# Layer 1 takes its query tiles in the order 8, 0, 9, 1, 10, 2, ... 15, 7

**Profile.** How to read it: one execution, slowest core, us unless ns; L and a number is a source line. 1 busy time by engine, 2 the same in 40 slices (tenths; PEclk the granted TensorE clock), 3 DMA queues, 4 the chain that set the end, 5 groups by cost and what they waited for, 6 DMA issues and landing times.

```text
span 3620.6 us, 85780 instructions; the slowest of 8 cores (3591.2 to 3620.6 us)
## 1 busy us (share of the span) xinstructions
PE 2724.7 (75%) x23352; PEld 1526.2 (42%) x23352; DVE 2303.5 (64%) x3911; ACT 1914.0 (53%) x4059; POOL 2218.6 (61%) x2938
## 2 busy tenths in 40 slices
PE   4888888887777777757788888886966667677757
PEld 2555555543333333323455555555533333233323
DVE  5555555444788888785555555553557787677884
ACT  4676777743445555442466666666344444444540
POOL 6555555413888888884455545552268887788881
PEclk9999999997888888858999999998978887678858
DMA  6312211146676776768522222221777677766756
GB/s 153 63 37 48 42 39 39 32 146 135 127 134 127 138 130 133 132 118 229 151 49 46 45 41 42 46 49 22 225 128 126 119 133 128 117 119 119 138 103 204
DMA packets 904362, 375.56 MB, mean 104 GB/s; under 512 B 713488, under 2 KB 877968, under 8 KB 903904
## 3 DMA queue, kind: packets, MB, share of 16 engines
q1 hardware_dynamic: 791136, 277.67, 35.6%
q0 software_dynamic: 103488, 58.72, 12.7%
q10 hardware_dynamic: 9280, 33.69, 2.4%
HBM read 171.25 MB, written 101.06 MB: 75 GB/s over the span
## 4 chain that ended last, share of the span: by engine, by line
PE 34%; DVE 14%; issue 13%; DMA 12%; POOL 11%; SPq 9%; ACT 6%; DVEq 1%; ACTq 0%; POOLq 0%
DMA sb_work<-sb_work 9%; PE ps L454 9%; DVE sb_work L1098 7%; POOL sb_work L1307 7%; SPq L1433 6%; PE ps L593 6%; PE ps L425 5%; PE ps L560 4%; DVE sb_work L1067 2%; PE ps L512 2%; PE ps L506 2%; ACT sb_work L828 2%; PE ps L671 2%; PE ps L647 2%; ACT ps L857 1%
## 5 line engine op out<-in xcount | busy, mean ns | idle before, releaser
L1307 POOL TENSOR_TENSOR sb_work<-sb_work 128x896 bf16<-128x896 f32 (+9 forms) x816 | 1124.3, 1388 | 289.7 <-DMA sb_work<-sb_work 163.6
L1098 DVE TENSOR_TENSOR_SCAN sb_work<-ps,sb_cf 128x640 f32<-128x640 f32 (+8 forms) x528 | 805.7, 1565 | 300.9 <-ACT ps L857 211.8
L857 ACT ACTIVATE ps<-ps 128x896 f32<-128x896 f32 (+9 forms) x816 | 607.1, 758 | 646.3 <-PE ps L647 643.3
L828 ACT ACTIVATE sb_work<-ps,sb_cf 128x512 bf16<-128x512 f32 (+1 forms) x1024 | 661.6, 664 | 226.1 <-PE ps L560 219.6
L454 PE MATMUL ps<-sb_wi,sb_hT 128*128 128x512 bf16 (+1 forms) x2112 | 642.8, 395 | 28.4 <-DVE sb_qk L988 24.9
L1098 DVE TENSOR_TENSOR_SCAN sb_work<-ps,sb_work,sb_cf 128x640 f32<-128x640 f32 (+5 forms) x288 | 521.5, 1852 | 87.1 <-ACT ps L857 76.2
L647 PE MATMUL ps<-sb_kT,sb_q 64*128 64x512 bf16 (+3 forms) x1392 | 385.8, 391 | 198.9 <-DVE sb_work L1098 180.3
L593 PE MATMUL ps<-sb_Vb,sb_work 128*128 128x129 bf16 x4352 | 467.8, 227 | 83.1 <-ACT sb_work L828 53.2
L593 PEld LDWEIGHTS ps<-sb_Vb,sb_work 128*128 128x128 bf16 x4352 | 327.0, 101 | 398.4 <-issue 256.8
L560 PE MATMUL ps<-sb_q,sb_kT 128*128 128x128 bf16 x4352 | 449.9, 226 | 0.0
L671 PE MATMUL ps<-sb_work,sb_Vb 128*64 128x128 bf16 x4368 | 237.0, 252 | 279.5 <-DMA sb_work<-sb_work 275.4
(11 more groups left out here) (96 smaller groups left out, 3418.0 us busy)
## 6 DMA issues: line engine op xcount, KB each, us to landing
sb_work<-xp SPq DMA_DIRECT2D x64, 512.0 KB, 5.9
sb_wi<-win POOLq DMA_DIRECT2D x32, 1024.0 KB, 10.5
k0p<-sb_stg SPq DMA_DIRECT2D x128, 128.0 KB, 1.9
v0p<-sb_stg SPq DMA_DIRECT2D x128, 128.0 KB, 2.1
x1p<-sb_work ACTq DMA_DIRECT2D x32, 512.0 KB, 3.7
k1p<-sb_stg SPq DMA_DIRECT2D x128, 128.0 KB, 2.0
v1p<-sb_stg SPq DMA_DIRECT2D x128, 128.0 KB, 2.0
sb_work<-x1p SPq DMA_DIRECT2D x32, 512.0 KB, 6.1
```

The lines of the kernel that those rows point to most:

```text
L828: ins = act.activation(out=o_, in_=i_, func=AF.Exp, bias=cf[:, F_BT + g * 16 + x["d"]:F_BT + g * 16 + x["d"] + 1])
L857: act.activation(out=z, in_=z, func=AF.Sigmoid, scale=-0.125).then_inc(sem["act_sg"], 1)
L1098: dve.tensor_tensor_scan(out=WW[:nq, h, cc:cc + wd][:, ::-1], data0=z[:, ::-1], data1=m_, initial=1.0 if x["first"] else WW[:nq, h, cc + w ...
L1307: pool.tensor_tensor(out=a16[n % NA][:nq, 0:wd], in0=WW[:nq, h, cc + 1:cc + wd + 1], in1=WW[:nq, h, cc:cc + wd], op=ALU.subtract).then_inc ...
```

**Timings so far.**

- median of 3 runs: 3619.16 us (3617.8 to 3620.89)
- profiled execution: 3622.35 us
- its span on the slowest core: 3620.6 us (cores: 3591.2 to 3620.6)
- TensorE matmul busy: 2724.7 us, 75%
- VectorE (DVE) busy: 2303.5 us, 64%
- GpSimd (POOL) busy: 2218.6 us, 61%
- ScalarE (ACT) busy: 1914.0 us, 53%

**Computes.**

```python
def stick_breaking_core(q, k, v, q_pos, k_pos):
    z = jnp.einsum('bqhd,bkhd->bhqk', q.astype(jnp.float32), k.astype(jnp.float32)) * (DH_B ** -0.5)
    before = k_pos[None, :] < q_pos[:, None]
    log_beta = jax.nn.log_sigmoid(z)
    log_keep = jnp.where(before, log_beta - z, 0.0)
    log_keep_after = lax.cumsum(log_keep, axis=3, reverse=True) - log_keep
    a = jnp.where(before, jnp.exp(log_beta + log_keep_after), 0.0)
    return jnp.einsum('bhqk,bkhd->bqhd', a, v.astype(jnp.float32))

def sweep_query_blocks(core, q, k, v):          # Q_BLOCK = 128
    for i in range(seq // Q_BLOCK):
        lo, hi = i * Q_BLOCK, (i + 1) * Q_BLOCK
        outs.append(core(q[:, lo:hi], k[:, :hi], v[:, :hi], ...))
    ...

    y = (o.reshape(b, s, D_B).astype(x.dtype) * jax.nn.silu(gate)) @ w_out
```

**Change tried.** The order of the tiles becomes 8, 0, 9, 1, 10, 2, 11, 3, 12, 4, 13, 5, 14, 6, 15, 7 for every head pair, and the products of all tiles end at W_TOP. The one-time-per-pair memset at W_MID is gone. Four consecutive tiles (8, 0, 9, 1 and so on: a "quad") share the output bank in PSUM and are copied, gated and stored as one, as tiles 0 to 3 were before. The helper `behind1`, which is unchanged, finds for every scan the last earlier unit of the same head whose columns of WW it overwrites; the scan waits for the subtraction of that unit. The widths of the units, their number and the arithmetic stay as they were. The projections are placed by the same rule, which now sees another sequence of costs.

```diff
--- before.py
+++ after.py
@@ -91,7 +91,8 @@
 BK_S0, BK_AV0, BK_T0, BK_P0 = 0, 2, 5, 6
 BK_Z1, BK_AV1, BK_P1 = 0, 6, 7
 NZ, NA, LAG = 3, 4, 4
-W_TOP, W_MID = TW, 1032
+W_TOP = TW
+ORDER1 = [8 * y + 2 * b + x for b in range(4) for x in range(2) for y in (1, 0)]
 
 
 def tiles(si):
@@ -123,18 +124,19 @@
 def units1(si):
 
     out = []
-    for i in range(16):
+    for i in ORDER1:
         nk = i + 1
-        top = W_MID if i < 8 and i % 2 else W_TOP
         parts = [(0, nk)] if nk <= 8 else [(nk // 2, nk), (0, nk // 2)]
         for c, (k0, k1) in enumerate(parts):
             for h in range(2):
-                out.append(dict(i=i, h=h, nq=128, j0=k0 * 128, wd=(k1 - k0) * 128, cc=top - (nk - k0) * 128, first=c == 0,
-                                last=k0 == 0, own=True, diag=c == 0, mid=top == W_MID))
+                out.append(dict(i=i, h=h, nq=128, j0=k0 * 128, wd=(k1 - k0) * 128, cc=W_TOP - (nk - k0) * 128, first=c == 0,
+                                last=k0 == 0, own=True, diag=c == 0, quad=(i % 8) // 2, at=i % 2 + 2 * (i // 8),
+                                opens=i % 2 == 0 and i >= 8 and c == 0, closes=i % 2 == 1 and i < 8))
     if si:
         for j0, wd, own in ((PAST, TS, True), (1024, 1024, False), (0, 1024, False)):
             for h in range(2):
-                out.append(dict(i=16, h=h, nq=TS, j0=j0, wd=wd, cc=j0, first=own, last=j0 == 0, own=own, diag=own, mid=False))
+                out.append(dict(i=16, h=h, nq=TS, j0=j0, wd=wd, cc=j0, first=own, last=j0 == 0, own=own, diag=own, quad=4, at=0,
+                                opens=own, closes=j0 == 0))
     return out
 
 
@@ -150,6 +152,13 @@
                 break
         out.append(found)
     return out
+
+
+def quad1(row, q):
+
+    if q == 4:
+        return row[:, S:TW]
+    return row[:, 0:S].rearrange("p (y b x) -> p b y x", y=2, b=4)[:, q]
 
 
 def blocks(si):
@@ -632,12 +641,14 @@
             def scores1(ph, si, n, us):
                 g, x = n // len(us), us[n % len(us)]
                 w = ph * NG + g
-                s_, bi = w % 2, x["i"] // 4
+                s_ = w % 2
                 if n >= NZ:
                     pe.wait_ge(sem["dve_sc"], C("dve_sc", (ph, n - NZ)))
-                if x["first"] and x["h"] == 0 and x["i"] % 4 == 0:
-                    pe.wait_ge(sem["act_pq"], C("act_pq", (w, bi, 0)))
-                    pe.wait_ge(sem["d_kT%d" % (bi % 2)], C("d_kT%d" % (bi % 2), (w, bi)))
+                if x["opens"] and x["h"] == 0:
+                    top = {8: 2, 10: 2, 12: 3, 14: 3, 16: 4}[x["i"]]
+                    pe.wait_ge(sem["act_pq"], C("act_pq", (w, top, 0)))
+                    for bi in (top - 1, top):
+                        pe.wait_ge(sem["d_kT%d" % (bi % 2)], C("d_kT%d" % (bi % 2), (w, bi)))
                 if not x["own"] and x["j0"] == 1024 and x["h"] == 0:
                     pe.wait_ge(sem["d_kTc"], C("d_kTc", w))
                 keys = kT[s_] if x["own"] else kTc
@@ -653,10 +664,10 @@
                 g, x = n // len(us), us[n % len(us)]
                 w = ph * NG + g
                 s_, nq, kw, i = w % 2, x["nq"], min(128, x["wd"]), x["i"]
-                b = g * len(blocks(si)) + i // 4
-                if x["first"] and i % 4 == 0 and b:
+                b = g * len(blocks(si)) + x["quad"]
+                if x["opens"] and b:
                     pe.wait_ge(sem["act_oS"], C("act_oS", (ph, b - 1)))
-                if x["first"] and i % 2 == 0:
+                if x["opens"]:
                     pe.wait_ge(sem["pool_V"], C("pool_V", (w, i // 4, i % 4 if i < 16 else 0)))
                 if not x["own"] and x["j0"] == 1024:
                     pe.wait_ge(sem["d_vc"], C("d_vc", w))
@@ -668,7 +679,7 @@
                     for h in range(2):
                         r0, r1 = h * 64, (h + 1) * 64
                         V = Vb[s_][:kw, kt, r0:r1] if x["own"] else Vc[:, kt, r0:r1]
-                        ins = pe.matmul(PS[r0:r1, BK_AV1, (i % 4) * 128:(i % 4) * 128 + nq], V, aT[(n + h) % NA][:kw, k, 0:nq],
+                        ins = pe.matmul(PS[r0:r1, BK_AV1, x["at"] * 128:x["at"] * 128 + nq], V, aT[(n + h) % NA][:kw, k, 0:nq],
                                         start=x["first"] and k == 0, stop=x["last"] and k == nk - 1, skip_group_check=True)
                 ins.then_inc(sem["pe_av"], 1)
                 C.up("pe_av", (ph, n))
@@ -874,9 +885,9 @@
                     n = i - LAG - 1
                     if 0 <= n < NR:
                         g, x = n // len(us), us[n % len(us)]
-                        if x["h"] == 0 and x["last"] and (x["i"] % 4 == 3 or x["i"] == 16):
-                            b = g * len(blocks(si)) + x["i"] // 4
-                            nt = blocks(si)[x["i"] // 4][2]
+                        if x["h"] == 0 and x["closes"]:
+                            b = g * len(blocks(si)) + x["quad"]
+                            nt = blocks(si)[x["quad"]][2]
                             act.wait_ge(sem["pe_av"], C("pe_av", (ph, n)))
                             if b >= 2:
                                 act.wait_ge(sem["pool_oT"], C("pool_oT", (ph, b - 2)))
@@ -1297,11 +1308,6 @@
                         g, x = n // L, us[n % L]
                         nq, wd, cc, h = x["nq"], x["wd"], x["cc"], x["h"]
                         pool.wait_ge(sem["dve_sc"], C("dve_sc", (ph, n)))
-                        if x["mid"] and x["first"] and x["i"] == 1 and h == 0:
-                            pool.wait_ge(sem["pool_df"], C("pool_df", (ph, n - 2)))
-                            pool.memset(WW[:, :, W_MID:W_MID + 1], 1.0).then_inc(sem["pool_one"], 1)
-                            C.up("pool_one", (ph, g))
-                            pool.wait_ge(sem["pool_one"], C("pool_one", (ph, g)))
                         if n >= NA:
                             pool.wait_ge(sem["d_aT%d" % (n % NA)], C("d_aT%d" % (n % NA), (ph, n - NA)))
                         pool.tensor_tensor(out=a16[n % NA][:nq, 0:wd], in0=WW[:nq, h, cc + 1:cc + wd + 1], in1=WW[:nq, h, cc:cc + wd],
@@ -1323,12 +1329,12 @@
                     m = n - LAG - 1
                     if 0 <= m < NR:
                         g, x = m // L, us[m % L]
-                        if x["h"] == 0 and x["last"] and (x["i"] % 4 == 3 or x["i"] == 16):
-                            bi = x["i"] // 4
-                            b, nt, t0 = g * len(blocks(si)) + bi, blocks(si)[bi][2], bi * 512
+                        if x["h"] == 0 and x["closes"]:
+                            b, nt = g * len(blocks(si)) + x["quad"], blocks(si)[x["quad"]][2]
+                            o_, g_ = quad1(oT[:, g, :], x["quad"]), quad1(gt_[(ph * NG + g) % 2][:, 0:TW], x["quad"])
+                            in_ = oS[b % 2][:, :nt] if x["quad"] == 4 else oS[b % 2].rearrange("p (y x) -> p y x", y=2)
                             pool.wait_ge(sem["act_oS"], C("act_oS", (ph, b)))
-                            pool.tensor_tensor(out=oT[:, g, t0:t0 + nt], in0=oS[b % 2][:, :nt], in1=gt_[(ph * NG + g) % 2][:, t0:t0 + nt],
-                                               op=ALU.mult).then_inc(sem["pool_oT"], 1)
+                            pool.tensor_tensor(out=o_, in0=in_, in1=g_, op=ALU.mult).then_inc(sem["pool_oT"], 1)
                             C.up("pool_oT", (ph, b))
 
             def mark(k):
```

**Predicted.** VectorE's scans and GpSimd's subtractions were taken to set the pace: 81.6 busy + 8.5 new wait + 1.5 DMA waits = 91.6 us per head pair, 3.5 less; sixteen pairs give 56, so 3619 - 56 = 3563 us, range 3500 to 3630.

**After the run.** The kernel now needs 1.5% more time.

The kernel became slower: 3678.7 us (median of 4 runs) against 3620.0 us, ratio 1.0154 with the 95% interval 1.0135 to 1.0172. The profiled execution took 3676.37 us; its cores span 3650.5 to 3674.5 us. The medians here cover every run; the ratios leave out runs in which the cores of one die showed a lower granted clock than the others and ran longer, as in one of the four here (3755.86 us).

The account below looks back on a forecast made before the run.

Parts of the forecast that it names:

- The hoped-for gain: Layer-1 short tiles: mixing long and short units removes most waiting, up to 13.5 us a head pair, down to GpSimd's 81.6.
- VectorE and GpSimd set the pace: Layer-1 prompt part: VectorE's scans and GpSimd's subtractions pace each 95.1 us head pair; GpSimd is busy 81.6 us of it.
- The idle time of the short tiles comes from too little work in a ring of four to seven units, so turns of long and short recover it: Layer-1 short tiles: units end before the scan-to-next-scores ring turns; four long units per stretch recover up to 13.5 us.
- 1.5 us are left for DMA waits behind the load: Layer-1 head pair: allowance of 1.5 us for DMA waits that remain behind the weight load.
- The change adds a wait two units back where it was four, worth 8.5 us: Long tiles' first scans: shared scan-buffer columns make GpSimd idle 1.1 us, eight times, about 8.5 us a head pair.
- One head pair takes 95.1 us before the change: Layer-1 prompt part: one head pair repeats every 95.1 us, from 1167.58 to 1262.72, the base for the 3.5 us saving.
- The same saving in both phases: Both layer-1 passes: 3.5 us less for each of sixteen head pairs, 56 us in all.
- The strongest way to the other side: Two-back wait meets GpSimd's casts and gates and TensorE's projection pieces: 5 us more a head pair, 3643 us; slower 0.11.

**Why the prediction was wrong.**

The forecast was 56 us faster; the kernel became slower by 1.5%, 57.9 us at the last head pair. A layer-1 phase does the same work for 8 head pairs, and the time of one is called a turn. The turn of the first layer-1 phase went from 97.3 to 99.7 us, that of the second from 114.3 to 119.0 us. The main cause has two halves. The hoped-for gain did not arise, because about half of the idle time in the short tiles (tiles 0 to 7) was not made by their shortness: it is GpSimd standing still while a weight load of 1 MB slows the transposing DMAs, and this costs 5.4 us per head pair in the old order and 5.1 us in the new one (measured by cutting the load to a corner). And the new order added waits: VectorE's first scan of a long tile now waits for the subtraction of a short one just ahead of it, which with columns of their own for the short tiles gave back 1.8 of the 2.6 us lost per turn in the first phase, and 2.4 of 2.7 with the load cut as well. Of the 4.7 us lost in the second phase the same remedy, possible there for tiles 0 to 3 only, gave back 0.7 us, cache traffic carries 1.1 us, and about 3 us stay open.

Point by point:

- **VectorE and GpSimd set the pace.** Right in part. They are the busiest engines of the loop: in the first phase GpSimd works 81.1 us and VectorE 77.7 us of the turn of 97.3. Their work hardly changed (81.4 and 77.4 us after), so what grew is idle time: GpSimd's from 16.3 to 18.2 us, and from 22.3 to 27.0 us in the second phase. But neither engine is full. Cutting a load that neither of them works on took 5.4 us off the turn, so waits set it as much as their work does.
- **The idle time of the short tiles comes from too little work in a ring of four to seven units, so turns of long and short recover it.** This step failed. It took the place of the idle time for its cause. In the timeline the weight load is issued just ahead of it, and in the 10.6 us behind that issue a transpose took 6.9 us to land, where it takes 2.3 us with the load cut to a corner. With the load cut, the old order's wait of 5.88 us ahead of tile 5 was gone, VectorE's idle time in tiles 1 to 7 fell from 13.0 to 7.1 us, and the turn fell from 97.3 to 91.9 us. The 3.6 us ahead of tile 3 stayed, so part of the idea may hold. But with the load cut and the short tiles given columns of their own, the mixed order took 92.2 us against 91.9 of the old: mixing alone recovered nothing, as VectorE idled 15.2 us per head pair in the one and 14.4 in the other. The Trainium skill, "DMA: Bandwidth & Descriptors", section "Issuing engines are not separate DMA queues", says that DMAs started by different engines end up on the same 16 DMA engines and interleave; by that rule the load shares the DMA engines with the transposes, though GpSimd issues the one and SyncE the others, and the 6.9 against 2.3 us agree.
- **1.5 us are left for DMA waits behind the load.** This is the term of the sum that was mis-sized; the forecast turn of 91.6 us was GpSimd's busy time of 81.6, 8.5 for the new wait and these 1.5. The row of the kernel before already had 40.2 us of such waits in 600, or 6.4 us per turn of 95.1. GpSimd's wait for transposes measured 10.8 us per head pair in the first phase (7.1 before) and 17.4 in the second (12.2 before). Of the 10.8, 5.3 us stayed with the load cut. With this and the 6.2 us that GpSimd waited for scans in the place of 8.5, the sum gives 81.6 + 6.2 + 10.8 = 98.6 us, near the measured 99.7.
- **The change adds a wait two units back where it was four, worth 8.5 us.** Half right. Such waits were there before, 14 per head pair: a long tile's first scan writes the very column that the subtraction of the previous tile's lower half still reads as its upper neighbour. The new order has 18, behind a short unit in place of a long one. The 8.5 us were put down as idle time of GpSimd (eight times 1.1 us, which is 8.8), but GpSimd's wait for scans went from 7.2 to 6.2 us; it was VectorE's waits for GpSimd that grew, from 6.6 to 12.2 us. What they cost is less: with columns of their own for the short tiles the first phase's turn was 98.4, 97.8 and 97.9 us in three kernels against 99.7, 100.05 and 99.8 us, so the waits cost 1.8 us of a loss of 2.6 us there, and 2.4 of 2.7 us with the weight load cut.
- **One head pair takes 95.1 us before the change.** This was a single turn of one core; the mean of that core's seven turns is 97.9 us and that of all cores 97.3. The difference is as large as two thirds of the 3.5 us that were to be gained.
- **The same saving in both phases.** Wrong. The forecast used rows of the first phase alone. The second lost twice as much. Its slices on the page show VectorE at 60 to 89% and not at 80% and more, and it idled 27.2 us per turn where the first idled 19.7. Its cache loads and the transpose of cached keys, cut to a sixteenth, explain 1.1 of its 4.7 us; moving the loads to long units only moved the stall with them and gained 1.9 us.
- **The strongest way to the other side** (casts, gates and projections in the way of the wait, 5 us per head pair, 3643 us) had the right sign, and the trace shows two of the three at their place. In the new order GpSimd gates a finished group of four tiles (1.16 us) right ahead of the subtractions of tiles 0, 2, 4 and 6, and 10.1 of VectorE's 12.2 us of waits for GpSimd lie ahead of the four long tiles behind them (9, 11, 13 and 15). A projection piece of 1.89 us stands ahead of the scores in the stall of about 4 us at the start of every head pair, in either order. No run moved gates, casts or projections, so none of them has a price.
- **A lower clock of TensorE** is a rival that the forecast did not name: the granted clock in the second layer-1 phase was 0.79 to 0.82 before and 0.77 to 0.78 after. It does not carry the loss. In the old order with the cache traffic cut to a sixteenth two cores had 0.75 and 0.76 there and the other six 0.82 to 0.84, and the turns were 108.3 and 107.7 us against 107.9 to 108.5.

What stays open: about 3 us per head pair in the second phase. Own columns could be given only to tiles 0 to 3 there, and 10 of its 18 waits two units back stayed. With these columns and the cache traffic cut to a sixteenth VectorE still waited 5.5 us for GpSimd ahead of tiles 13 and 15 and the sample tile, which are among them, where the old order with the same cut waited 2.6 us for it; this points at these waits. The other candidate is the longer waits for transposes that the new order has in every pair of kernels (by 2.1 to 5.2 us). No run separated the two.

**What to carry to other kernels.**

Idle time gathered in one stretch of a loop is not yet caused by the work of that stretch: look at what was issued just ahead of it (here a 1 MB load behind which transposes took 6.9 us and not 2.3), and whether its cost moves with the work or with the load. Before changing an order, list which earlier unit each step waits for in both orders, down to the last shared column, and what else stands in the queue of the engine that it waits for. And take the rows for a sum from each phase that runs the code, and from the mean of many turns: the second phase lost twice as much here, and one turn was 2.8 us shorter than its core's mean.

**What the runs showed of the hardware.**

- A load of 1 MB issued from GpSimd landed after 10.2 us in the stretch shown. The transposes beside it landed after 6.9 us before and 8.0 us after the change; with the load cut to 4 KB those in its place landed after 2.3 us. Over all cores and the turns of the first layer-1 phase the medians of the transposes in the 10.6 us behind the load were 7.6 and 8.3 us, and 2.3 and 2.4 us with the load cut. In a 10.2 us stretch behind that load GpSimd was busy 5.38 us in the kernel before and 3.98 us after.
- Taking away a wait can leave its time standing under another name. With columns of their own for the short tiles' products, VectorE's waits for GpSimd fell from 12.2 to under 1 us per head pair and those for the sigmoid rose from 10.1 to 20.3 us; the turn fell by 1.3 us.
- The granted TensorE clock of the profiled executions went from 0.869-0.877 before to 0.857-0.864 after, while TensorE's matmul work stayed at 23352 instructions. It is lower in the kernel that idles more; why is not shown. Layer 0 is sensitive to it and layer 1 hardly: in one execution of the old order with the cache traffic cut two cores had 0.83 and 0.84 up to the first layer-1 phase and took 905 and 900 us for it, where the other six had 0.95 or more and took 859 to 866 us. Their turns in that layer-1 phase, at 0.81 and 0.82, were 98.3 and 96.8 us, and those of the others, at 0.85 to 0.88, 96.4 to 97.8 us.
